# Convolution taps spread over three engines in a hybrid S5/mLSTM/attention trunk

### What is the reference?

```python
SEQ, D, M_CONV = 2048, 1024, 4

def causal_conv(x, w, b):
    xp = pad(x, M_CONV - 1 zeros in front of the sequence)
    out = xp[:, 0:seq] * w[0]
    for t in range(1, 4):
        out = out + xp[:, t:t + seq] * w[t]
    return out + b

proj = hn @ w_in
s5_u, s5_z, m_in, m_z = split(proj)
xs = scan(a_bar, s5_u @ b_bar)              # complex, 64 groups, 64 states each
y = (xs @ c_mat).real                       # then d_skip, gelu, the gated unit
xc = silu(causal_conv(m_in, conv_w, conv_b))
gates = concatenate([xc, m_in]) @ w_if + b_if
# q, k from xc; v, o from m_in; mlstm_cell; w_out; then the attention layer
```

### What was edited?

ScalarE makes all four tap products and also copies the edge columns. Product 1 goes to `xst[b]` (the later place of the silu's result), products 2 and 3 to the two new tiles `tap`. GpSimd adds products 2 and 3 behind its table of the next group; VectorE adds product 1 to the accumulator and then GpSimd's sum. ScalarE starts products 1 to 3 once VectorE has finished the convolution of the step before and the store of `xst[b]` of four steps before has landed. The weights' high and low parts are made in two halves of 128 x 512, in the steps s % 4 = 1 and 2 in place of one whole in s % 4 = 2. The two output rows `yo` get tiles of their own, which makes room for `tap`.

```diff
--- before.py
+++ after.py
@@ -1064,16 +1064,6 @@
                             matrices(i)
 
 
-def split_weights_hi(nc, act, raw, w):
-
-    return nc.scalar.copy(w[:, 0], raw[:])
-
-
-def split_weights_lo(nc, raw, w):
-
-    return nc.vector.tensor_tensor(w[:, 1], raw[:], w[:, 0].bitcast(F32), ALU.subtract)
-
-
 def split_product(nc, out, w, x, n=KC):
 
     for k in range(n):
@@ -1115,9 +1105,10 @@
         wv = [pair() for _ in range(2)]
         wo = [pair(OC) for _ in range(2)]
         cz = pair(OC)
-        yo = [cut(OC) for _ in range(2)]
+        yo = [sb(f"s5_y_row{j}", [P, OC])[:] for j in range(2)]
         zz = cut(2 * (NCH + 1)).rearrange("p (a k) -> p a k", a=2)
         acc = [cut(BT) for _ in range(2)]
+        tap = [cut(BT) for _ in range(2)]
         bank = [ctx.enter_context(nc.psum_tensor(f"p2_bank{j}", [P, 512], F32)) for j in range(8)]
         two = lambda j, n: bank[j][:, 0:2 * n].rearrange("p (a n) -> p a n", a=2)
         pv, py, pg, pgate = two(0, NCH), [two(1, OC), two(2, OC)], bank[3:6], bank[6:8]
@@ -1128,14 +1119,14 @@
         w_in, w_hi, w_lo, g_done, evac = S("w_in w_hi w_lo done evacuated")
         m_out = [m.sem(f"p2_m_out{j}") for j in range(NB)]
         xc_out = [m.sem(f"p2_xc_out{j}") for j in range(NB)]
-        copied, tapped, conv, xc_ready, carried, gate_done, gate_copied, gate_summed = S(
-            "copied tapped conv xc_ready carried gate_done gate_copied gate_summed")
+        copied, tapped, conv, xc_ready, edge_zero, gate_done, gate_copied, gate_summed = S(
+            "copied tapped conv xc_ready edge_zero gate_done gate_copied gate_summed")
         wif_in = [m.sem(f"p2_wif_in{j}") for j in range(2)]
         s5_in = [m.sem(f"s5_in{j}") for j in range(3)]
         circle_in = [m.sem(f"s5_circle_in{j}") for j in range(2)]
         v_done, v_read, y_done, y_read, z_ready = (m.sem(f"s5_{n}") for n in "v_done v_read y_done y_read z_ready".split())
         y_out = m.sem("s5_y_out")
-        tab_ready = m.sem("s5_tab_ready")
+        tab_ready, edge, later_summed = m.sem("s5_tab_ready"), m.sem("p2_edge"), m.sem("p2_later_summed")
         table, step = Tally(m.sem("s5_table")), Tally(m.sem("p2_step"))
 
         w_cols = a["ev_w_in"][0].rearrange("(k p) n -> p k n", p=P)
@@ -1180,7 +1171,7 @@
                         sp.dma_start(wif[i % 2][:], w2[i]).then_inc(wif_in[i % 2], 16)
                         if i + 1 < SECS:
                             if i:
-                                sp.wait_ge(w_lo, i)
+                                sp.wait_ge(w_lo, 2 * i)
                             at_col = 2 * D + (i + 1) * P
                             sp.dma_start(raw[:], w_cols[:, :, at_col:at_col + P]).then_inc(w_in, 16)
                     if s + 2 < G2:
@@ -1198,12 +1189,22 @@
                     if s >= 2:
                         act.wait_ge(xc_ready, s - 1)
                     nc.scalar.copy(mb[b][:, 3:3 + BT], pg[s % PG][:]).then_inc(copied, 1)
+                    if b:
+                        nc.scalar.copy(mb[b][:, 0:3], mb[b - 1][:, BT:BT + 3]).then_inc(edge, 1)
+                        act.wait_ge(edge, (NB - 1) * i + b)
+                    elif s == 0:
+                        act.wait_ge(edge_zero, 1)
                     act.wait_ge(copied, s + 1)
                     act.sem_inc(evac, 1)
-                    act.wait_ge(carried, s + 1)
-                    w0 = ROWS["conv_w"] + i
-                    nc.scalar.activation(acc[s % 2], mb[b][:, 0:BT], ACT.Identity, scale=m.cols[:, w0:w0 + 1],
+                    weight = lambda j: m.cols[:, ROWS["conv_w"] + KC * j + i:ROWS["conv_w"] + KC * j + i + 1]
+                    nc.scalar.activation(acc[s % 2], mb[b][:, 0:BT], ACT.Identity, scale=weight(0),
                                          bias=m.cols[:, ROWS["conv_b"] + i:ROWS["conv_b"] + i + 1]).then_inc(tapped, 1)
+                    if i:
+                        act.wait_ge(xc_out[b], 16 * i)
+                    if s:
+                        act.wait_ge(conv, s)
+                    for j, product in enumerate((xst[b], *tap)):
+                        nc.scalar.activation(product, mb[b][:, j + 1:j + 1 + BT], ACT.Copy, scale=weight(j + 1)).then_inc(tapped, 1)
                     act.dma_start(m.m_d.rearrange("(t p) (b n) -> t p b n", p=P, b=NB)[i, :, b],
                                   mb[b][:, 3:3 + BT]).then_inc(m_out[b], 16)
 
@@ -1235,12 +1236,13 @@
                         y(s - 1)
                     if s >= 2:
                         xc(s - 2)
-                    if s < LAST and s % NB == 2 and s // NB + 1 < SECS:
-                        w = s // NB + 1
-                        act.wait_ge(w_in, 16 * w)
-                        if w >= 2:
-                            act.wait_ge(g_done, NB * (w - 1))
-                        split_weights_hi(nc, act, raw, whl[w % 2]).then_inc(w_hi, 1)
+                    if s < LAST and s % NB in (1, 2) and s // NB + 1 < SECS:
+                        w, h = s // NB + 1, s % NB - 1
+                        if h == 0:
+                            act.wait_ge(w_in, 16 * w)
+                            if w >= 2:
+                                act.wait_ge(g_done, NB * (w - 1))
+                        nc.scalar.copy(whl[w % 2][:, 0, HALVES[h]], raw[:, HALVES[h]]).then_inc(w_hi, 1)
 
                 for b in range(NB):
                     act.wait_ge(m_out[b], 16 * KC)
@@ -1255,6 +1257,10 @@
 
             @block.gpsimd
             def _(pool):
+                def later_taps(s):
+
+                    pool.wait_ge(tapped, 4 * (s + 1))
+                    nc.gpsimd.tensor_tensor(tap[0], tap[0], tap[1], ALU.add).then_inc(later_summed, 1)
 
                 for g in range(G2):
                     e = g % 2
@@ -1272,6 +1278,9 @@
                     nc.gpsimd.tensor_tensor(cs[e][:, 0], cs[e][:, 0], pt[:, 1], ALU.subtract).then_inc(tab_ready, 1)
                     nc.gpsimd.tensor_tensor(cs[e][:, 1], cs[e][:, 1], pt[:, 0], ALU.add).then_inc(tab_ready, 1)
                     pool.wait_ge(tab_ready, 2 * g + 2)
+                    if g:
+                        later_taps(g - 1)
+                later_taps(LAST - 1)
 
             @block.vector
             def _(v):
@@ -1308,45 +1317,30 @@
                     tt(cz[:, 1], wo[1][:, 0], wo[1][:, 1], ALU.add).then_inc(z_ready, 1)
                     v.wait_ge(z_ready, 2 * j + 2)
 
-                def carry(s):
-
-                    i, b = divmod(s, NB)
-                    if i:
-                        v.wait_ge(tapped, s - 3)
-                        v.wait_ge(conv, s - 3)
-                    if b == 0:
-                        nc.vector.memset(mb[b][:, 0:3], 0.0).then_inc(carried, 1)
-                    else:
-                        v.wait_ge(copied, s)
-                        nc.vector.tensor_copy(mb[b][:, 0:3], mb[b - 1][:, BT:BT + 3]).then_inc(carried, 1)
-
                 def taps(s):
                     i, b = divmod(s, NB)
-                    v.wait_ge(tapped, s + 1)
-                    for j in range(1, 4):
-                        w = ROWS["conv_w"] + KC * j + i
-                        ins = stt(out=acc[s % 2], in0=mb[b][:, j:j + BT], scalar=m.cols[:, w:w + 1], in1=acc[s % 2],
-                                  op0=ALU.mult, op1=ALU.add)
-                        if j < 3:
-                            L(ins)
-                    ins.then_inc(conv, 1)
+                    v.wait_ge(tapped, 4 * (s + 1))
+                    L(tt(acc[s % 2], acc[s % 2], xst[b], ALU.add))
+                    v.wait_ge(later_summed, s + 1)
+                    tt(acc[s % 2], acc[s % 2], tap[0], ALU.add).then_inc(conv, 1)
 
                 def sum_gates(b):
                     v.wait_ge(gate_copied, 2 * b + 2)
                     part = slice(b * BT, (b + 1) * BT)
                     tt(m.gacc[:, part], m.gacc[:, part], gacc_m[:, part], ALU.add).then_inc(gate_summed, 1)
 
+                nc.vector.memset(mb[0][:, 0:3], 0.0).then_inc(edge_zero, 1)
                 L(nc.vector.memset(zz[:, :, 0:1], 0.0))
                 for s in range(LAST + 1):
                     if s < LAST:
-                        carry(s)
                         rotate(s)
                     if s:
                         taps(s - 1)
-                    if s < LAST and s % NB == 2 and s // NB + 1 < SECS:
-                        w = s // NB + 1
-                        v.wait_ge(w_hi, w)
-                        split_weights_lo(nc, raw, whl[w % 2]).then_inc(w_lo, 1)
+                    if s < LAST and s % NB in (1, 2) and s // NB + 1 < SECS:
+                        w, h = s // NB + 1, s % NB - 1
+                        v.wait_ge(w_hi, 2 * (w - 1) + h + 1)
+                        part = HALVES[h]
+                        tt(whl[w % 2][:, 1, part], raw[:, part], whl[w % 2][:, 0, part].bitcast(F32), ALU.subtract).then_inc(w_lo, 1)
                 for b in range(NB):
                     sum_gates(b)
                 v.wait_ge(gate_summed, NB)
@@ -1359,7 +1353,7 @@
```

(2 more changed lines are left out.)

### Where does the old version spend its time?

How to read it: one execution, slowest core, us unless ns; L and a number is a source line. 1 busy time by engine, 2 the same in 40 slices (tenths; PEclk the granted TensorE clock), 3 DMA queues, 4 the chain that set the end, 5 groups by cost and what they waited for, 6 DMA issues and landing times. The chain is left out here.

```text
span 1363.1 us, 16272 instructions; the slowest of 8 cores (1326.7 to 1363.1 us)
## 1 busy us (share of the span) xinstructions
PE 1062.1 (78%) x5745; PEld 857.7 (63%) x5745; DVE 821.1 (60%) x1536; ACT 454.1 (33%) x948; POOL 377.7 (28%) x423
## 2 busy tenths in 40 slices
PE   1168999999989899998938346797906589599677
PEld 0056888878776677776718335696805377497455
DVE  1866466666547999999956951242108635445664
ACT  0166542223222222222334233231204423453362
POOL 0000012344546545455514920110019300000030
PEclk9669999999999999898967768898959679799779
DMA  9272524344445545564429554789053232263003
GB/s 295 96 242 68 122 80 128 114 131 152 134 149 160 168 132 170 148 173 136 147 86 303 136 77 119 158 230 220 2 118 91 55 117 90 62 176 104 0 3 91
DMA packets 187812, 176.55 MB, mean 130 GB/s; under 512 B 58676, under 2 KB 156460, under 8 KB 186572
## 3 DMA queue, kind: packets, MB, share of 16 engines
q1 hardware_dynamic: 124804, 111.16, 28.9%
q10 hardware_dynamic: 59632, 50.99, 12.6%
q0 software_dynamic: 3296, 13.37, 4.8%
HBM read 134.00 MB, written 41.48 MB: 129 GB/s over the span
## 5 line engine op out<-in xcount | busy, mean ns | idle before, releaser
L965 PE MATMUL pg<-hT,w_hl 128*128 128x512 f32 (+1 forms) x384 | 149.8, 390 | 7.3 <-DVE w_hl L847 7.2
L967 PE MATMUL pg<-hT,w_hl 128*128 128x512 f32 (+1 forms) x384 | 144.5, 376 | 0.0
L966 PE MATMUL pg<-hT,w_hl 128*128 128x512 f32 (+1 forms) x384 | 144.4, 376 | 0.0
L1605 DVE TENSOR_TENSOR slab_parts<-slab_raw,slab_parts 128x1024 fp32r<-128x1024 f32 (+1 forms) x80 | 81.6, 1048 | 95.5 <-ACT slab_parts L1598 95.3
L1080 PE MATMUL p_bank<-hT,w_hl 128*128 128x512 f32 x256 | 107.4, 420 | 16.4 <-DVE w_hl L1074 12.7
L1328 DVE SCALAR_TENSOR_TENSOR s_region<-m_blk,cols,s_region 128x512 f32<-128x512 f32 x96 | 114.0, 1188 | 3.4
L1081 PE MATMUL p_bank<-hT,w_hl 128*128 128x512 f32 x256 | 103.8, 406 | 0.0
L1082 PE MATMUL p_bank<-hT,w_hl 128*128 128x512 f32 x256 | 103.2, 403 | 0.0
L1598 ACT CAST slab_parts<-slab_raw 128x1024 fp32r<-128x1024 f32 (+1 forms) x80 | 64.4, 837 | 84.6 <-PE j_out L146 46.4
L847 DVE TENSOR_TENSOR w_hl<-w_raw,w_hl 128x512 fp32r<-128x512 f32 x50 | 38.3, 790 | 87.4 <-ACT w_hl L660 87.1
L965 PEld LDWEIGHTS pg<-hT,w_hl 128*128 128x128 f32 x384 | 73.1, 190 | 23.1 <-DVE w_hl L847 9.4
(11 more groups left out here) (519 smaller groups left out, 2584.3 us busy)
## 6 DMA issues: line engine op xcount, KB each, us to landing
w_raw<-in_ev_w_in SPq DMA_DIRECT2D x50, 256.0 KB, 3.5
ada_and_rows<-in_ada_w POOLq DMA_DIRECT2D x64, 192.0 KB, 6.0
arena<-in_ada_w SPq DMA_DIRECT2D x8, 1024.0 KB, 21.0
u_d<-stage ACTq DMA_DIRECT2D x32, 256.0 KB, 2.8
s5w_d<-gate_sums ACTq DMA_DIRECT2D x32, 256.0 KB, 3.4
s_region<-u_d SPq DMA_DIRECT2D x64, 128.0 KB
s_wt<-s5w_d SPq DMA_DIRECT2D x32, 256.0 KB
m_d<-m_blk ACTq DMA_DIRECT2D x32, 256.0 KB, 3.8
```

Of the source, the lines that this page charges most:

```text
L965: nc.tensor.matmul(out, w[:, 0, k, :], x[:, 0, k, :], start=(k == 0), stop=False)
L966: nc.tensor.matmul(out, w[:, 0, k, :], x[:, 1, k, :], start=False, stop=False)
L967: last = nc.tensor.matmul(out, w[:, 1, k, :], x[:, 0, k, :], start=False, stop=(k == KC - 1))
L1605: last = self.nc.vector.tensor_tensor(to(p[:, 1]), of(self.raw[i % self.RAW][:]), to(p[:, 0]).bitcast(F32), ALU.subtract)
```

### What were the times without the change?

| | |
|---|---|
| median of 3 runs | 1360.34 us (1360.26 to 1362.69) |
| the profiled execution | 1365.03 us, span 1363.1 us on the slowest core |
| spans of the 8 cores | 1326.7 to 1363.1 us |
| busy over the span | PE 78%, DVE 60%, ACT 33%, POOL 28% |

### What was predicted before the run?

TensorE and VectorE, both nearly full, take turns ending a step; TensorE's 1543 matmuls at full rate need 270 us of the 297 us stage, 27 us less. Two thirds taken: 1360.3 less 18 is 1342 us, range 1332 to 1357.

### What happened to the run time?

Change in run time: +1.5%.

The changed kernel takes 1385.26 us (median of 5, 1381.32 to 1419.68) against 1360.37 us before: 1.015 times, 95% interval 1.01 to 1.02. It is slower.

What follows compares the result with a forecast made beforehand.

Steps and rivals of the forecast that it cites:

- VectorE drops by at least 1.7 us a step: Scan-and-convolution stage: three fused taps of 1.18 us leave VectorE, two adds come in; at least 1.7 of some 9.1 us saved.
- GpSimd's add costs twice 1.04 us, and GpSimd isn't full: Same stage: GpSimd's new add costs 67 us in all on top of 146 us, leaving GpSimd not full.
- The chain of products, GpSimd's add, table and rotation stays a microsecond inside two TensorE steps: Stage's dependency chain, with a table of about 4.6 us: fits with about a microsecond spare, some gain lost there.
- TensorE should hardly wait: TensorE in the stage: its waits for the weights' low half and scan result, 12.7 and 4.8 us, should nearly vanish.
- ScalarE can carry three more products of 0.82 us: ScalarE in the stage: three added products, 79 us in all beside its small present load, do not fill it.
- The gain is 18 of at most 27 us: Whole stage: two thirds of the possible 27 us is won, 18 us, and nothing later absorbs it.
- The bound: TensorE in the stage: 1543 matmuls at the full window's rate, 200 in 35 us, take 270 us; at most 27 us gained.
- The other side, at 1376 us,: Stage's ScalarE-GpSimd-VectorE handoff sets the step: each of 32 steps grows about half a microsecond, 1376 us; slower given 0.09.

### Why was the prediction wrong?

It forecast 1342 us, with 0.86 for faster; the kernel takes 1385 us, 1.5% slower. The main cause: VectorE and GpSimd hold each other up, and the change moved GpSimd's work, and 1.4 us more of it per step, onto VectorE's rotation. The rotation's own instructions went from 4.63 to 7.68 us a step (148.1 to 245.7 us over 32 steps). With the third add given back to VectorE, and GpSimd left with its table alone, the kernel takes 1353.7 us, 0.992 times before.

Point by point, what it said in italics. The stage is the scan and convolution, from the first scan to the last; its lengths and TensorE's times are means of the eight cores.

- *VectorE drops by at least 1.7 us a step.* This is the step that failed. The taps did drop, from 3.56 to 1.51 us a step, and the edge copies and the weights' low part gave another 0.56. But the price of the rest was taken as fixed, from an order in which GpSimd began at the end of the rotation and fell on the taps. After the change the scan took 1444 ns in place of 691 and a 48-element operation 684 in place of 205. VectorE's instructions add up to 9.49 us a step against 9.05.
- *GpSimd's add costs twice 1.04 us, and GpSimd isn't full.* The add took 1.44 us, less than forecast, and GpSimd was indeed far from full, 175 us of the 297 from 405 to 702 us. Idle share was the wrong measure: what counts is whose instructions stand beside it. An add of that size on a scratch tile, which nothing waited for, lengthened the stage from 261.2 to 274.4 us.
- *The chain of products, GpSimd's add, table and rotation stays a microsecond inside two TensorE steps.* The chain was named, but reckoned with an undisturbed rotation. Making GpSimd's table wait for the products, with no add at all, lengthened the stage from 261.2 to 274.2 us, since the table then ran beside the scan. With two of the three products moved ahead of that wait, and GpSimd's add kept, the stage took 286.6 us, against 285.5 with all three behind it.
- *TensorE should hardly wait.* Its waits for the weights fell from 12.7 to 4.1 us, but its wait for the rotation's result rose from 4.8 to 13.9 us. In all it stood for 20.4 us of the stage against 13.9 before. Its granted clock fell to half after such stands and cost 11.6 us against 6.5.
- *ScalarE can carry three more products of 0.82 us.* Right: 0.71 to 0.72 us each, and its load was not the limit; with the same products and no add on GpSimd the kernel was quicker than before.
- *The gain is 18 of at most 27 us.* Too much even without GpSimd's add: the best of the kernels won 8.6 us in the stage and 0.8% of the time. The bound was read on the slowest core, where TensorE's idle time (16.2 us) and its loss by the clock (11.9 us) were 28 us; over the eight cores they were 20.4 us. In the best kernel 10.8 us of these stayed, and VectorE stood for 32.6 us waiting for TensorE. The table's work lay there on the three adds, which took 3.22 us a step and not three times 0.69.
- *The other side, at 1376 us,* had the step set by the handoff from ScalarE to GpSimd to VectorE and back: half a microsecond more a step. The size per step was right, 8.70 to 9.21 us, but the path was another: VectorE waited for GpSimd's sum only once, for 1.2 us. It did not stand, its instructions were stretched. That the size agrees is luck.

The Trainium skill, page "SBUF — State Buffer", section "Who interferes with whom", states that a VectorE instruction with two SBUF inputs contends with a GpSimd instruction that reads SBUF, and one with at most one SBUF input does not, outside modes that use both port pairs. The same section of the Trainium skill calls the port pair that they share an exclusive lock. The trace agrees as to which instructions suffer: those with two SBUF inputs were stretched (205 to 684 ns), those that read PSUM and one SBUF tile ran 0.68 us with GpSimd's add going on beside them. It agrees on the lock as well: in a step after the change a 48-element operation began at 633.50 us and ended at 634.24, and GpSimd's operation beside it ended at 634.18.

What stays open: how much of the 24.3 us between the changed kernel's stage and the one with all adds on VectorE is the exchange between the two engines, how much the longer way of each step's result through TensorE, and how much TensorE's clock, which cost 11.6 us in the one and 2.3 us in the other. The three come together in every run made here. Open too is why the median grew by 24.9 us when the mean span of the cores grew by 17.5.

### What carries over to other kernels?

Before moving an elementwise operation from VectorE to GpSimd, look at what VectorE runs at the moment when GpSimd will have its inputs. If that is a row of short operations with two SBUF inputs, most of them last until GpSimd's own instruction ends (0.7 us for one that took 0.2 alone), and a GpSimd that is idle for 41% of the stage, as here, is no sign that the move is free. And a wait put on an engine off the critical path delays all that stands behind it in its queue: here the table, 4.4 us in the step shown beside the add's 1.4, was most of what came to lie on the scan.

### What did the runs show of the hardware?

- What VectorE pays beside a busy GpSimd hardly follows the size of its instruction. A 48-element operation went from 205 to 684 ns (+479) and a 512-element one from 693 to 1358 (+665).
- Who pays depends on the pairing. Beside the fused taps before the change, GpSimd's 256-element operations took 999 and 1116 ns and the taps 1188; beside the rotation after, they took 775 and 735 ns and VectorE bore the loss.
- GpSimd's add of 512 elements took 1.44 us, 2.1 times VectorE's 0.69 us, while its 256-element operations took 0.735 us (mean of the shorter group). So doubling the time of a short one, as the prediction did from a contended row, gave 2.08 us for 1.44.
- TensorE's granted clock went from full (2.4 GHz) to half (1.2 GHz) after TensorE had stood idle: before the change, on core 4, it was idle from 472 to 475 us and ran at half until 481. The kernel in which it stood least also lost least by the clock: 8.5 us idle and 2.3 us lost with all adds on VectorE, 20.4 and 11.6 us in the changed kernel.
